# Rearranging the second layer's solo block and spreading a tile's closing steps in the first layer's attention

### What does this kernel compute?

```python
u = rms_norm(h, norm_g) @ w_in          # q, k, v, gate, index q/k/weights, retention q, k, v, gate
q, k = rms_norm(a_q) , rms_norm(a_k)    # 8 query heads, 2 key heads of 64
score = sum_h relu(q_idx @ k_idx) * w_idx          # per query and key
keep the 256 highest scores of each query          # sparse attention
attn = softmax(q @ k + mask) @ v
ret  = rms_norm(retention(rotary(r_q), rotary(r_k), r_v))   # chunkwise recurrent, carries a state
mixed = concat(attn * silu(a_gate), ret * silu(r_gate))
h = h + mixed @ w_out
h = h + sigmoid(rms_norm(h, ple_norm_g) @ ple_gate) * (p @ ple_proj)
```

### What does the change do?

In the first layer's attention a tile's T0 and T1 are done two tiles later instead of one, pp1 one tile later, and NORM stands at the end of a tile; T0 and T1 take bank 2 or 3 in turn with P, and `TB` goes. In the gated block the last tile's low halves are first in VectorE's step, and aq's projection stands ahead of the last keys. In the solo block rk0 and two quarters of rk1 move forward, GpSimd makes all low halves from piece 44 on (chunks 10 and 11), 36 pieces instead of 28 fall before the heads, the search ends at atom 50 of 73 and the selection at 58, three OUT atoms are kept for after the heads, the squares and NORM are in halves, and PP comes behind NORM. The diff, cut:

```diff
-                return n >= shared_from and (n - shared_from) % every == 0
+                return n >= shared_from and (n - shared_from) % every == 0 or all_from is not None and n >= all_from
...
+                            if s == n_all:
+                                halves_of(s - 1)
...
-                            if 1 <= s <= n_all:
-                                for j in range(2):
-                                    hidden_low(dve, use["T", s - 1, j], at(s - 1), 4 * j, H_SCALE, 2 * (s - 1) + j, P)
+                            if 1 <= s < n_all:
+                                halves_of(s - 1)
...
                                 keys(s - 2)
+                        if solo:
+                            w, b = use["kvi", n_all - 1], first_use(1, 1)
+                            pe.wait_ge(w.freed, w.n + 1)
+                            for split, count in split_to(n_pieces):
+                                pe.wait_ge(S(split), count)
+                            projection(layer, b, own[0], 2, P).then_inc(b.filled, 1)
                         keys(n_all - 1)
...
-                load_piece, high, low, low_pool, split_to, n_pieces = splitter(layer, later_loads, stages, shared_from=0, every=2)
+                load_piece, high, low, low_pool, split_to, n_pieces = splitter(layer, later_loads, stages, shared_from=0, every=2, all_from=6 * KT - 4)
...
-                order += [("PJ", "aq", q) for q in range(4)]
-                order += [("IQ",), ("IQT",), ("IQC",), ("QSQ",), ("QSS",)]
-                beside = {1: [("QF",)], 2: [("QHI",)], 3: [("QLO",)], 4: [("DEC", 0), ("QT",)], 5: [("QTC",)]}
+                order += [("IQ",), ("PJ", "rk0", 0), ("PJ", "rk0", 1), ("IQT",), ("IQC",), ("QSQ",), ("QSS",)]
+                first = [("rk0", 2), ("rk0", 3)] + [("rv0", q) for q in range(4)] + [("rk1", 0), ("rk1", 1)]
+                beside = {1: [("QF",)], 2: [("QHI",), ("DEC", 0)], 3: [("QLO",)], 4: [("QT",)], 5: [("QTC",), ("RVC", 0)]}
...
-                atom(("O",), ("OSQ",), ("MSS",), ("PP", 0))
-                atom(("PP", 1), ("M1",))
-                atom(("U", last_tile))
-                atom(("MTR",), ("MTRC",), ("ST", last_tile))
+                atom(("O",), ("OSQ",), ("MSS",))
+                atom(("M1",), ("U", last_tile))
+                atom(("ST", last_tile), ("MTR",), ("MTRC",))
...
-                SEARCHED, CHOSEN = len(atoms) * 52 // 76, len(atoms) * 57 // 76
+                KEPT = 3
+                SEARCHED, CHOSEN = len(atoms) * 50 // 73, len(atoms) * 58 // 73
...
-                            pieces_to(IH + (ready_at["PLE"] - IH) * used_atoms // CHOSEN)
+                            pieces_to(IH + (ready_at[9] - IH) * used_atoms // CHOSEN)
...
                 for m, (h, n) in enumerate(pairs):
+                    order.extend(late)
+                    late.clear()
...
-                    if len(late) > 1:
-                        order.append(late.pop(0))
+                pieces_to(n_pieces)
                 order += [("MIX",)]
-                while used_atoms < len(atoms):
+                while used_atoms < len(atoms) - 1:
                     next_atom()
-                pieces_to(n_pieces)
-                order += [("MT",), ("MTC",)]
-                order += [("OUT", 0, 2), ("OUT", 0, 3), ("ADD", 0), ("OUT", 1, 2), ("OUT", 1, 3), ("ADD", 1), ("NORM",)]
-                order += [("T", 0), ("TC", 0), ("T", 1), ("TC", 1)]
+                order += [("MT",)]
+                next_atom()
+                order += [("MTC",)]
+                order += [("OUT", 0, 2), ("OUT", 0, 3), ("ADD", 0), ("SQUARE", 0), ("OUT", 1, 2), ("OUT", 1, 3), ("ADD", 1), ("SQUARE", 1), ("NORM",)]
+                order += [("PP", 0), ("PP", 1), ("T", 0), ("TC", 0), ("T", 1), ("TC", 1), ("PPC", 0), ("PPC", 1)]
...
-                TAIL = ("ahead0", "MT", "out0", "out1", "NORM", "ahead1", "T0", "T1")
+                TAIL = (("pp1", 0), ("T0", 1), ("T1", 1), ("MT", 0), ("ahead0", 0), ("out0", 0), ("out1", 0), ("NORM", 0), ("ahead1", 0), ("T0", 0), ("T1", 0))
...
-            WIDE = [[], [("MT", 0)]] + [[("out0", q)] for q in range(4)] + [[("out1", q)] for q in range(4)] + \
-                [[("pp0", 0)], [], [("NORM", 0), ("T0", 0)], [], [("T1", 0)], [("pp1", 0)]]
+            WIDE = [[("pp1", 0)], [("MT", 0)], [("T0", 0)]] + [[("out0", q)] for q in range(4)] + [[("T1", 0), ("PIN", 0)]] + \
+                [[("out1", q)] for q in range(4)] + [[], [], [("NORM", 0)], [("pp0", 0)]]
+            NARROW = [[("pp1", 0)], [("MT", 0)], [("T0", 0), ("PIN", 0)], [("out0", 0), ("out0", 1)], [("out0", 2), ("out0", 3)],
+                      [("T1", 0), ("out1", 0), ("out1", 1)], [("out1", 2), ("out1", 3)], [("NORM", 0), ("pp0", 0)]]
+            behind = {"PIN": 0, "pp0": 0, "T0": 2, "T1": 2}
...
-                elif deferred and kind == "T1" and len(groups(ORDER[turn[1] + 1])) == 1:
-                    use[turn] = TB.next()
+                elif deferred and kind in ("T0", "T1"):
+                    use[turn] = rT.next()
```

86 lines of the change are left out of this document (50 added, 36 removed).

### Where does the old version spend its time?

How to read it: one execution, slowest core, us unless ns; L and a number is a source line. 1 busy time by engine, 2 the same in 40 slices (tenths; PEclk the granted TensorE clock), 3 DMA queues, 4 the chain that set the end, 5 groups by cost and what they waited for, 6 DMA issues and landing times. The chain is left out here.

```text
span 1104.9 us, 16362 instructions; the slowest of 8 cores (34.0 to 1104.9 us)
## 1 busy us (share of the span) xinstructions
PE 944.8 (86%) x5844; PEld 524.7 (47%) x5844; DVE 741.6 (67%) x1485; ACT 548.6 (50%) x1037; POOL 400.3 (36%) x556
## 2 busy tenths in 40 slices
PE   4779978998999999869888889887999689997965
PEld 3544433443555555535555555443555334453632
DVE  3866877677988878568787775425566557558661
ACT  5736755972333334155665655324334347773641
POOL 1840003623444444333222322003334428873450
PEclk8989998999999999979999999899999889998988
DMA  6521112421000001042323222118343123230230
GB/s 209 170 70 68 68 49 76 147 91 49 11 20 10 20 15 53 1 149 86 115 85 106 97 93 87 58 50 267 110 133 108 34 87 98 84 106 29 96 115 23
DMA packets 52826, 92.28 MB, mean 84 GB/s; under 512 B 8448, under 2 KB 18176, under 8 KB 52736
## 3 DMA queue, kind: packets, MB, share of 16 engines
q1 hardware_dynamic: 52320, 91.06, 25.5%
q10 hardware_dynamic: 416, 0.09, 0.0%
HBM read 74.35 MB, written 16.78 MB: 82 GB/s over the span
## 5 line engine op out<-in xcount | busy, mean ns | idle before, releaser
L378 PE MATMUL PS<-W,H 128*128 128x512 f16 (+1 forms) x2280 | 508.9, 379 | 29.6 <-DVE U L2241 10.6
L378 PEld LDWEIGHTS PS<-W,H 128*128 128x128 f16 x2280 | 222.4, 99 | 272.9 <-issue 14.2
L1739 PE MATMUL PS<-W,H 128*128 128x512 f16 x576 | 137.2, 395 | 6.8 <-DVE H L397 5.1
L350 ACT ACTIVATE W<-U,cols 128x512 f16<-128x512 f32 (+1 forms) x168 | 114.7, 707 | 16.2 <-DMA U<-w_chunks 10.4
L364 POOL TENSOR_SCALAR U<-U,cols 128x512 f32<-128x512 f32 (+1 forms) x76 | 63.1, 831 | 136.4 <-ACT W L350 134.7
L1142 DVE TENSOR_SCALAR_CACHE_REDUCE KIT<-SC,cand,rank 128x384 bf16<-128x384 f32 (+1 forms) x124 | 107.8, 870 | 3.1
L366 POOL TENSOR_TENSOR W<-U,W 128x512 f16<-128x512 f32 x80 | 102.6, 1282 | 6.7
L357 DVE SCALAR_TENSOR_TENSOR W<-U,cols,W 128x512 f16<-128x512 f32 (+1 forms) x96 | 86.0, 912 | 14.2 <-ACT W L350 13.9
L1739 PEld LDWEIGHTS PS<-W,H 128*128 128x128 f16 x576 | 57.4, 101 | 77.1 <-issue 12.4
L3065 DVE SCALAR_TENSOR_TENSOR U<-PS,U 128x512 f16<-128x512 f32 (+3 forms) x96 | 53.2, 555 | 50.7 <-ACT U L2944 49.8
L2944 ACT ACTIVATE U<-PS 128x512 f16<-128x512 f32 (+3 forms) x96 | 46.9, 489 | 71.6 <-PE PS L3112 71.6
(11 more groups left out here) (287 smaller groups left out, 1451.9 us busy)
## 6 DMA issues: line engine op xcount, KB each, us to landing
U<-w_chunks SPq DMA_DIRECT2D x176, 256.0 KB, 3.3
U<-x_prompt SPq DMA_DIRECT2D x16, 512.0 KB, 4.0
p_spill<-U SPq DMA_DIRECT2D x8, 512.0 KB, 4.3
h_spill<-U SPq DMA_DIRECT2D x8, 512.0 KB, 2.8
U<-h_spill SPq DMA_DIRECT2D x8, 512.0 KB, 4.9
KIT<-p_spill SPq DMA_DIRECT2D x8, 512.0 KB, 6.2
U<-w_kvi SPq DMA_DIRECT2D x16, 164.0 KB, 4.4
q_spill<-U SPq DMA_DIRECT2D x8, 256.0 KB, 3.3
```

The costliest lines, as they stand in the source:

```text
L350: nc.scalar.activation(hi, stage, ACT.Copy, scale=gain).then_inc(S("whi"), 1)
L378: last = nc.tensor.matmul(b.ap[0:r, 0:w], H16[:, x, k, here], slot[:, y, k, 0:w], start=k == 0 and x + y == 0, stop=k == KT - 1 and x == 1)
L1739: last = nc.tensor.matmul(b.ap, H16[:, x, k, here], slot[:, y, k, :], start=starts and k == ks[0] and x + y == 0, stop=stops and k == ks[- ...
```

### How fast was the old version?

| | us |
|---|---|
| median of 3 runs (1107.81 to 1109.95) | 1109.5 |
| the profiled execution | 1106.57 |
| its span on core 0 (first to last instruction) | 1104.9 |
| TensorE busy, core 0 | 944.8 (86%) |
| VectorE / ScalarE / GpSimd busy | 741.6 / 548.6 / 400.3 |
| mean granted TensorE clock, core 0 | 0.953 |

### What was predicted before the run?

Core 0 alone sets the time; TensorE's work is fixed, its idle time and the clock's falls can go. Span 1070.4 - 12 + 3 = 1061.4, plus 1.7 and 2.9, gives 1066 us; range 1050 to 1087.

### Faster or slower?

Faster: a run takes 2.8% less time than it did.

The changed kernel took a median of 1081.1 us against 1109.7 for the kernel before on the same chip. The ratio is 0.972 (95% interval 0.969 to 0.976): **2.8% faster**, inside the stated range of 1050 to 1087, but 15 us above the stated 1066 and outside the 1056 to 1076 that the text gave its own forecast. In some executions the cores of one die show a lower granted clock and the time is some per cent longer (one of the changed kernel's four, 1132.7 us); the ratios leave these out. The profiled execution took 1074.94 us, 1.8 more than its span. The span itself is 1073.1 us, 11.7 longer than the 1061.4 that the prediction adds up to; that is the gap to explain.

A forecast was written before the change was run, and what follows sets the result against it.

The forecast's parts named there:

- Part 1: First layer's attention, a tile's fillers spread over two: 23.5 + 2.5 - 11 - 3 = 12 us faster.
- Part 2: Gated block's last tile and query projection: the 4.57 us wait before key/value goes, index transposes start 10.2 us earlier.
- Part 5: Tail, from the last V's end to the span's end: 36.6 us instead of 47.1.
- Part 3: Second layer's scoring, search (69.5 us) and selection (13.8 us long): first QK 12.9 us earlier in all.
- Part 4: Second layer's heads, from first QK to the last V's end: 39.0 us instead of 50.1.
- (b): First layer's attention: T's stalls in shared banks cost 28 us, so nothing is gained there; 1078 us, chance 0.15.
- (c): Second layer: GpSimd's operations stretch, a weight piece takes 3.03 us, and GpSimd becomes the bound; 1082 us, chance 0.12.
- (a): No stalls in banks 2 and 3 (11 us), no clock fall in tail and selection (4): 1051 us, chance 0.12.
- (d): Second layer: GpSimd's pieces and rotations both stretch, rotations from 4.8 to 7.8 us; 1106 us or 1118, chance 0.04.
- the 3 us set aside: Search: 3 us added for GpSimd's fuller queue and for weight pieces that hold up ScalarE's queue.
- the upper bound: Heads: 44 us, if ScalarE waits in its queue for weights that GpSimd has not yet let go.
- the lower bound of 37: Heads: 37 us, if the fallen clock behind the first QK is gone as well.

The follow-up runs named there:

- the bank experiment: The changed kernel with T0 and T1 in bank 1 again at their new places: 1100.6 us; first QK to index transposes 413.6 instead of 393.0.
- best2: The changed kernel without weight pieces in the selection, DEC(0) behind the fourth head, the transposes' two banks dealt the other way round: 1073.95 us, ratio 0.967.
- m1_apart: The changed kernel with M1 and the last state product U in two slots instead of one: 1080.26 us.
- aq_back: The changed kernel with the query projection back in the solo block and the last tile's low halves behind the key chain: 1103.08 us in one execution.

### Why was the prediction right, and where it was wrong?

The range held the time, and parts 1, 2 and 5 came out near their sums. Part 3 and part 4 did not. The time of 1081 is nearer to those of rivals (b), 1078, and (c), 1082, than to the forecast, but by neither's mechanism, as the rows below show.

**Part 1 held, with one term mis-sized.** Forecast 12 us, measured 15.1. TensorE's idle time fell by 8.0 us (42.25 to 34.22; the sum had 23.5 - 11 - 3 = 9.5), and its busy time by 7.1 us with the same work (236.95 to 229.88). That is the clock, 0.96 before and 0.98 after, and I had let one fall of 2.5 us go. The size of this term is the miss. The stalls in banks 2 and 3 exist as described (all of P's wait for its ring is 13.0 us, 0.4 before). V's wait for the attention's bank grew too, from 5.4 to 12.1 us, and the bank experiment shows that this isn't the shared banks' doing; why VectorE's division comes later was not looked into. Rival (b), stalls of 28 us and nothing won, is refuted by the stage itself: P's whole wait is 13.0 us and the stage won 15.1. The same wait refutes rival (a), which had no stalls there.

**Part 2 held.** 9.5 us instead of 10.2: key/value at once behind the gate product, 3.50 us for it (forecast 3.3), 5.35 for the projection (5.3), no late weights.

**Part 3 failed: 2.7 us of gain forecast, 8.9 lost.** Three steps of it were wrong.
*"Its work is unchanged, so signs are ready 10.2 us earlier too."* VectorE's work was unchanged but not its order, nor the bank of rk0. The text named neither the bank nor who needs it next. It cost 3.0 us, and `best2`, with the banks dealt the other way and DEC(0) late again, gives these back.
*"4 atoms of 1.3 us less."* The same two quarters of rk1 were counted twice: once as done before the search, once as 50 in place of 52, which is nothing else. The rows of the weight products in the search stage, before and then after (busy us, mean ns), show some eight products fewer (298 to 290; the first window ends one product short of the stage), not 24:

```profile
L1739 PE MATMUL PS<-W,H 128*128 128x512 f16 x297 | 65.2, 379 | 0.0
```

```profile
L1766 PE MATMUL PS<-W,H 128*128 128x512 f16 x290 | 65.6, 386 | 0.0
```

The 16 products that are missing from the saving x 0.22 are 3.5 us, and one fall of the clock (36 products in 9.62 us instead of 7.93) is 1.7. The waits came out 1.1 smaller than set (4.1, not 5.2). Together 4.1 us, the miss.
*"The selection stays 13.8 us long."* have VectorE busy for 13.5 of these 13.8 us, so whatever enters its queue there counts in full. Into it went the lows of more weight pieces (3.85 us, where before two low halves took 1.6) and the retention's steps that come with 8 atoms instead of 5 (2.3 us: two of ST, one of DEC). These two are 4.5 us, the miss. The text counted the atoms as TensorE's work alone.

**GpSimd was not the bound.** Rivals (c) and (d) needed longer pieces. In the search its groups in the changed kernel are (busy us, mean ns, idle; answers to the earlier trace rows):

```profile
L369 POOL TENSOR_TENSOR W<-U,W 128x512 f16<-128x512 f32 x13 | 15.9, 1227 | 1.1
L1554 POOL TENSOR_TENSOR U<-U,cosT 128x512 f32<-128x512 f32 x7 | 10.2, 1460 | 12.0 <-DVE U L1662 12.0
L367 POOL TENSOR_SCALAR U<-U,cols 128x512 f32<-128x512 f32 x10 | 8.8, 877 | 1.2 <-ACT W L353 1.2
```

A piece is 1.227 + 0.877 = 2.10 us as assumed. It was busy for 59.3 of 73.6 us, 81%, and waited 12.0 us for VectorE's DEC. The text wanted over 85% and no wait over 3 us; TensorE's waits for its rotations were 2.2 and 1.9. So the 3 us set aside were not needed for that, and it is luck that they made up for part of the misses above.

**Part 4 missed by 5 us and went to the upper bound.** 44.0 us instead of 39.0, the edge that the text itself gave. It was not what the bound was reasoned from (ScalarE waiting for GpSimd's weights): with the lows shared the heads stay the same. TensorE was busy for 38.55 us at a granted clock of 0.90, where 43.68 - 8.1 = 35.6 were expected (43.68 before, less the work that moved away), and it idled for 5.5 us instead of 3.4. So 3 us of the miss are the clock and 2 the waits: the 2.80 us for M1, which the sum had at nothing. The clock falls twice. The fall behind the first QK was there before too, which the lower bound of 37 hoped to lose and the sum kept; the six weight products in it then took 2.73 us, and 2.77 now. TensorE in the kernel before:

```profile
1009.35 2.73 PE L1739 MATMUL PS<-W,H 128*128 128x512 f16 x6
```

It only lasts 0.7 us longer now (the next four QK products took 1.76 us instead of 1.03). The other fall, behind the 2.80 us, is new and costs some 1.7 us: state product, transposes and V's there took 4.94 us, and 3.23 in m1_apart at full clock. In aq_back, with the same code for the heads, this fall came in the tail instead: from first QK to the last V's end it took 41.4 us with TensorE busy for 35.63, just what the text expected, and its tail was 3 us longer. The 2.80 us can't be had by setting M1 apart, since the low half of the probabilities then comes late; what would remove it was not found.

**Part 5 held** (37.6 for 36.6), helped by the fall of the clock that the sum had in GATE and that came in the heads. The lows were no obstacle: the last eight of GpSimd began at 1029.9 to 1044.6 and GATE at 1053.59, a cover of 7.8 us where the text had 5. The Trainium skill says in the GPSIMD Engine Reference, section Engine selection, that two-input elementwise work is about twice as slow on GpSimd. The trace agrees for a whole piece (2.10 us against 1.1), but not for the two-input instruction alone: those eight took 1.16 us each, against 1.10 for VectorE's mean and 0.74 for its shortest. The rest of a piece's 2.10 us is a second instruction (0.70 us at its median) that VectorE doesn't need; the prediction's "the rows agree" passes over that. The move wins all the same, 3.4 us from the first maximum to the end in one execution, of which 1.3 are plainly VectorE's queue.

What shortened heads and tail together (98.5 us before, 83.0 after) was otherwise not put back in any run: the kept OUT atoms, PP behind NORM, the halves of the squares and the weight pieces moved ahead. Their share is read from the stages and not shown by an experiment.

The misses partly cancel, which is luck: 18.2 us to the one side (gated block, scoring, search, selection, heads, tail) and 6.6 to the other (first layer and the sum set aside).

### What carries over to other kernels?

A stage that one engine fills (VectorE in 13.5 of 13.8 us) must be priced by everything that enters that engine's queue, also the small steps that ride along with another engine's work. When a result moves to another ring of banks, ask who takes that bank next and which step frees it; here dealing two banks the other way round gave 3.0 us, and putting transposes back into the output products' bank lost 20.6. Removing a wait pays only if nothing waits for the same chain a little later: two of the longest waits (REBASE's 7.0 us, M1's 2.80) gave nothing. Where the clock falls at one of two places from one execution to the next, compare the sum of both stages: here heads and tail each varied by 3 us with the same code, and in five of six executions their sum by 0.3.
